# Queries and outputs in order of token modulo 16, and the third pattern first in a pair's last block

## The diff under test

Within each block of 512 tokens, the queries (`QT`), the attention output (in PSUM and in `VY`) and the SiLU gate (`T1`) are kept in the order (token modulo 16, token div 16). `queries_of` selects a piece's queries or outputs in that order: for the first pattern 16 runs of 8 elements, for the second 4 runs of 32, for the third one run of 32. Keys and values keep their order. VectorE reorders the queries as it evacuates their projection, ScalarE the gate, and VectorE puts the tokens back in order when it multiplies the second branch's projection into `M`. The distance table has 640 columns, in the orders of the three patterns. In a pair's last block (`b == 3`) the tasks run third, second, second, first, first pattern, where they ran second, second, third, first, first; `VL2` is loaded ahead of `VL1`.

```diff
...
@@ -87,8 +87,8 @@
 def task(n, i):
 
     hp, b = n // 4, n % 4
-    kind = "s3" if i == 2 else "s12"
-    a = ((4, 6, 0, 0, 2) if b == 3 else (0, 2, 0, 4, 6))[i]
+    kind = "s3" if i == (0 if b == 3 else 2) else "s12"
+    a = ((0, 4, 6, 0, 2) if b == 3 else (0, 2, 0, 4, 6))[i]
     return hp, kind, b, a
 
 
@@ -103,12 +103,20 @@
     for jq in range(4):
         j = 4 * b + jq
         q = slice(j * 128, (j + 1) * 128)
-        out.append((0, q, slice((j - 1) * 128, j * 128) if j else None, q, j - 1, j, slice(jq * 128, jq * 128 + 128)))
+        out.append((0, jq, slice((j - 1) * 128, j * 128) if j else None, q, j - 1, j))
     for r in range(4):
         q = slice(512 * b + r, 512 * (b + 1), 4)
-        out.append((1, q, slice(512 * (b - 1) + r, 512 * b, 4) if b else None, q, 4 * r + b - 1, 4 * r + b,
-                    slice(r, 512, 4)))
+        out.append((1, r, slice(512 * (b - 1) + r, 512 * b, 4) if b else None, q, 4 * r + b - 1, 4 * r + b))
     return out
+
+
+def queries_of(block, pat, u):
+
+    if pat == 0:
+        return block.rearrange("p (r j m) -> p j r m", r=16, j=4)[:, u, :, :]
+    if pat == 1:
+        return block.rearrange("p (k r m) -> p r k m", k=4, r=4)[:, u, :, :]
+    return block[:, u * 32:(u + 1) * 32]
 
 
 def weight_chunks(d):
@@ -272,21 +280,25 @@
             begin(("s", l, t), bank, bank + 1)
             qt, kt = m.QT[hp % 2], m.KT[hp % 2]
 
-            def both(cols, k, q):
+            def both(cols, k, pat, u):
                 for hh in range(2):
                     r = slice(hh * 64, hh * 64 + 64)
-                    ins = mm(ps[bank + hh][:, cols], kt[r, k], qt[r, q], True, True)
+                    q = queries_of(qt[r, 512 * b:512 * (b + 1)], pat, u)
+                    out = ps[bank + hh][:, cols]
+                    if pat < 2:
+                        out = out.rearrange("p (a m) -> p a m", a=(16, 4)[pat])
+                    ins = mm(out, kt[r, k], q, True, True)
                 return ins
 
             if kind == "s12":
                 for u in range(2):
-                    pat, q, kprev, kcur, _, _, _ = pieces(b)[a + u]
+                    pat, nq, kprev, kcur, _, _ = pieces(b)[a + u]
                     if kprev is not None:
-                        both(slice(u * 256, u * 256 + 128), kprev, q)
-                    ins = both(slice(u * 256 + 128, u * 256 + 256), kcur, q)
+                        both(slice(u * 256, u * 256 + 128), kprev, pat, nq)
+                    ins = both(slice(u * 256 + 128, u * 256 + 256), kcur, pat, nq)
             else:
                 for r in range(16):
-                    ins = both(slice(r * 32, (r + 1) * 32), slice(r, S, 16), slice(512 * b + r, 512 * (b + 1), 16))
+                    ins = both(slice(r * 32, (r + 1) * 32), slice(r, S, 16), 2, r)
             end(("s", l, t), ins)
 
         opened = set()
@@ -310,22 +322,25 @@
                 if key not in opened:
                     begin(key, ob)
 
-                def pv(vbuf, tile, pcols, ocols):
+                def pv(vbuf, tile, pcols, pat, u):
                     first = key not in opened
                     opened.add(key)
                     vst = vbuf[:, tile, 0:128] if hh == 0 else vbuf[:, tile, 64:192]
-                    return mm(ps[ob][:, ocols], vst, pt[:, hh, pcols], first, False)
+                    p = pt[:, hh, pcols]
+                    if pat < 2:
+                        p = p.rearrange("p (a m) -> p a m", a=(16, 4)[pat])
+                    return mm(queries_of(ps[ob], pat, u), vst, p, first, False)
 
                 if kind == "s12":
                     for u in range(2):
-                        pat, q, kprev, kcur, tprev, tcur, ocols = pieces(b)[a + u]
+                        pat, nq, kprev, kcur, tprev, tcur = pieces(b)[a + u]
                         vbuf = m.VL1 if pat else m.VL0[hp % 2]
                         if kprev is not None:
-                            pv(vbuf, tprev, slice(u * 256, u * 256 + 128), ocols)
-                        ins = pv(vbuf, tcur, slice(u * 256 + 128, u * 256 + 256), ocols)
+                            pv(vbuf, tprev, slice(u * 256, u * 256 + 128), pat, nq)
+                        ins = pv(vbuf, tcur, slice(u * 256 + 128, u * 256 + 256), pat, nq)
                 else:
                     for r in range(16):
-                        ins = pv(m.VL2, r, slice(r * 32, (r + 1) * 32), slice(r, 512, 16))
+                        ins = pv(m.VL2, r, slice(r * 32, (r + 1) * 32), 2, r)
                 end(("pv", l, t, hh), ins)
                 v.done[key] = v.groups
             v.done["oall", l, hp] = v.groups
@@ -573,10 +588,8 @@
         def mask_pair(hp, i):
 
             for hh, pat in ((0, 0), (0, 1), (1, 0), (1, 1), (0, 2), (1, 2))[2 * i:2 * i + 2]:
-                if pat < 2:
-                    ins = act(m.MK[hp % 2][:, hh, pat, :], m.DIST, AF.Exp, -SLOPES[2 * hp + hh] * (1, 4)[pat])
-                else:
-                    ins = act(m.MK3[hp % 2][:, hh, :], m.DIST[:, 128:256], AF.Exp, -SLOPES[2 * hp + hh] * 16)
+                out = m.MK[hp % 2][:, hh, pat, :] if pat < 2 else m.MK3[hp % 2][:, hh, :]
+                ins = act(out, m.DIST[:, pat * 256:min(pat * 256 + 256, 640)], AF.Exp, -SLOPES[2 * hp + hh] * (1, 4, 16)[pat])
             ins.then_inc(sem["mk"], 1)
 
         def masks(n):
@@ -633,7 +646,9 @@
                     eng.wait_ge(sem["evac"][v.bank["o", l, 31, 1]], v.evac["o", l, 31, 1])
                 else:
                     eng.wait_ge(sem["yb"], l * 32 + n * 4 + s - 3)
-                act(m.T1[k % 4], ps[bank][:, :], AF.Silu).then_inc(sem["evac"][bank], 1)
+
+                act(m.T1[k % 4].rearrange("p (r m) -> p r m", r=16), ps[bank].rearrange("p (m r) -> p r m", r=16),
+                    AF.Silu).then_inc(sem["evac"][bank], 1)
 
         def merge(name):
             for n in range(8):
@@ -794,8 +809,12 @@
     for l in range(NL):
         def qk(hp, w, s):
             bank = result(("qk", l, hp, w, s))
-            dst = (m.QT if w == 0 else m.KT)[hp % 2]
-            eng.tensor_copy(out=dst[:, s * 512:(s + 1) * 512], in_=ps[bank][:, :]).then_inc(sem["evac"][bank], 1)
+            if w == 0:
+
+                eng.tensor_copy(out=m.QT[hp % 2][:, s * 512:(s + 1) * 512].rearrange("p (r m) -> p r m", r=16),
+                                in_=ps[bank].rearrange("p (m r) -> p r m", r=16)).then_inc(sem["evac"][bank], 1)
+            else:
+                eng.tensor_copy(out=m.KT[hp % 2][:, s * 512:(s + 1) * 512], in_=ps[bank]).then_inc(sem["evac"][bank], 1)
 
         for ii in range(8):
             qk(0, ii % 2, ii // 2)
@@ -810,7 +829,7 @@
             k = ("s", l, t)
             eng.wait_ge(sem["evac"][v.bank[k]], v.evac[k])
             if kind == "s12":
-                mk = m.MK[hp % 2][:, :, pieces(b)[a][0], :].rearrange("p h (o c) -> p h o c", o=1).broadcast_to([128, 2, 2, 256])
+                mk = m.MK[hp % 2][:, :, a // 4, :].rearrange("p h (o c) -> p h o c", o=1).broadcast_to([128, 2, 2, 256])
                 p = m.PT[t % 4].rearrange("p h (a c) -> p h a c", a=2)
             else:
                 mk = m.MK3[hp % 2][:, :, 32 * b:32 * (b + 1)].rearrange("p h (o c) -> p h o c", o=1).broadcast_to([128, 2, 16, 32])
@@ -825,8 +844,7 @@
             for hh in range(2):
                 r = slice(hh * 64, hh * 64 + 64)
                 bank = result(("o", l, n, hh))
-                tt(m.VY[r, hp, b * 512:(b + 1) * 512], ps[bank][r, :], m.DD[r, :],
-                   ALU.mult).then_inc(sem["evac"][bank], 1)
+                tt(m.VY[r, hp, b * 512:(b + 1) * 512], ps[bank][r, :], m.DD[r, :], ALU.mult).then_inc(sem["evac"][bank], 1)
 
         def next_qk(n, w):
             if n < 28:
@@ -863,7 +881,10 @@
                 key = ("mb", l, n, s, "g")
                 eng.wait_ge(sem["evac"][v.bank[key]], v.evac[key])
                 bank = result(("mb", l, n, s, "p"))
-                tt(m.M[:, n, s * 512:(s + 1) * 512], ps[bank][:, :], t1, ALU.mult).then_inc(sem["evac"][bank], 1)
+
+                tt(m.M[:, n, s * 512:(s + 1) * 512].rearrange("p (m r) -> p m r", r=16),
+                   ps[bank].rearrange("p (r m) -> p m r", r=16), t1.rearrange("p (m r) -> p m r", r=16),
+                   ALU.mult).then_inc(sem["evac"][bank], 1)
 
         for g in range(8):
             bank = result(("ws", l, g))
@@ -1019,8 +1040,8 @@
         load_v1(0)
         for hp in range(1, 8):
             load_v0(hp)
+            load_v2(hp)
             load_v1(hp)
-            load_v2(hp)
 
         eng.wait_ge(sem["pe"], v.done["oall", l, 7])
         eng.dma_start(out=m.GVB, in_=d["gvb"][l]).then_inc(sem["gvb"], 16)
...
+    by_residue = lambda a, n: a.reshape(128, 128 // n, n).transpose(0, 2, 1).reshape(128, 128)
...
-        "dist": np.concatenate([prev, cur], axis=1).astype(np.float32),
+        "dist": np.concatenate([by_residue(prev, 16), by_residue(cur, 16), by_residue(prev, 4), by_residue(cur, 4), cur],
+                               axis=1).astype(np.float32),
```

(10 more changed lines are left out.)

## The computation

```python
def reference(x, ...):                       # x (8, 2048, 1024), 4 layers
    for layer in range(4):
        h = rmsnorm(x, g_norm[layer])
        a_u, a_v, a_gate, q, k, v, b_gate, gate_logits = split(h @ w_in[layer])
        y_a = chunked_spatial_gating(gelu(a_u), gelu(a_v), ...) * silu(a_gate)
        y_b = dilated_attention(q, k, v) * silu(b_gate)
        g_a, g_b = split(sigmoid(gate_logits))
        merged = g_a * (y_a @ w_proj_a[layer]) + g_b * (y_b @ w_proj_b[layer])
        x = x + merged @ w_out[layer]
    return rmsnorm(x, g_final)

def dilated_attention(q, k, v):              # 16 heads of 64
    # three patterns (window, dilation): (128, 1), (512, 4), (2048, 16).
    # In a pattern, query t attends to keys t - j*dilation, j = 0..window//dilation,
    # scores / 8 - slope[head] * (t - key), softmax; so the tokens fall into `dilation`
    # residue classes, each in blocks of 128 that see themselves and the block before.
    # The three outputs are summed, weighted by their softmax denominators.
```

## The kernel as it stood

| | |
|---|---|
| time, median of 3 runs | 3945.34 us (3935.06 to 3956.91) |
| profiled execution: its time / span of the slowest core | 3941.72 us / 3940.2 us |
| spans of the eight cores | 3911.1 to 3940.2 us |
| TensorE matmul busy | 3722.6 us (94%) |
| VectorE busy / ScalarE busy | 1715.1 us (44%) / 1680.7 us (43%) |
| chain that ended last | TensorE 89%, DMA 7%, VectorE 1%, ScalarE 1% |
| mean granted TensorE clock of the eight cores | 0.967 to 0.973 |

### Profiler output for the unedited kernel

One profiled execution on the slowest core, in us unless ns is written; L12 is line 12 of the kernel. 1 busy time (PEld: TensorE's weight loads), 2 busy tenths in 40 slices (PEclk: granted clock), 3 DMA queues, 4 the chain that ended last, 5 costly groups with the idle time before them and its releaser, 6 DMA issues.

```text
span 3940.2 us, 80742 instructions; the slowest of 8 cores (3911.1 to 3940.2 us)
## 1 busy us (share of the span) xinstructions
PE 3722.6 (94%) x31168; PEld 2217.0 (56%) x31168; DVE 1715.1 (44%) x2713; ACT 1680.7 (43%) x2573; POOL 184.3 (5%) x216
## 2 busy tenths in 40 slices
PE   5898899999989989999989998999999998999997
PEld 4666645644656664654466665474446666546444
DVE  3355522443545542254345553244343555224435
ACT  3366632521246662432225665252122666415213
POOL 0000000000000000000000000000010000000000
PEclk8999999999999989999999998999999999999999
DMA  5433223223452222322443322222254233232224
GB/s 136 93 74 82 53 33 43 36 29 49 80 111 61 61 63 35 41 33 33 59 105 75 76 61 52 36 38 33 33 66 117 61 75 73 33 43 34 33 33 118
DMA packets 443456, 236.16 MB, mean 60 GB/s; under 512 B 204624, under 2 KB 438480, under 8 KB 443088
## 3 DMA queue, kind: packets, MB, share of 16 engines
q0 software_dynamic: 216448, 109.07, 21.8%
q1 hardware_dynamic: 226640, 121.93, 10.8%
HBM read 306.48 MB, written 33.55 MB: 86 GB/s over the span
## 4 chain that ended last, share of the span: by engine, by line
PE 89%; DMA 7%; DVE 1%; ACT 1%; issue 1%; POOL 0%; SPq 0%; DVEq 0%; ACTq 0%; POOLq 0%
PE ps L170 88%; DMA arena<-vd 5%; DMA arena<-w_in 2%; ACT arena L508 1%; DVE arena L749 1%; PE ps L229 1%; DVE arena L724 0%; DMA arena<-x 0%; PE ps L502 0%; DMA out<-arena 0%; PE ps L402 0%; POOL arena L979 0%; DVE arena L896 0%; DVE arena L773 0%; SPq L984 0%
## 5 line engine op out<-in xcount | busy, mean ns | idle before, releaser
L170 PE MATMUL ps<-arena 128*128 128x512 bf16 (+5 forms) x30880 | 3675.9, 294 | 164.2 <-DMA arena<-vd 70.7
L170 PEld LDWEIGHTS ps<-arena 128*128 128x128 bf16 (+1 forms) x30880 | 2176.6, 111 | 1661.4 <-issue 407.6
L508 ACT ACTIVATE arena<-ps 128x512 bf16<-128x512 f32 (+3 forms) x1760 | 1300.8, 751 | 1987.8 <-PE ps L170 1924.1
L724 DVE TENSOR_TENSOR arena<-ps,arena 128x512 bf16<-128x512 f32 (+3 forms) x800 | 529.4, 673 | 938.4 <-PE ps L170 864.3
L724 DVE TENSOR_TENSOR arena<-arena 128x1024 bf16<-128x1024 bf16 (+2 forms) x1028 | 626.2, 622 | 439.6 <-ACT arena L508 420.7
L798 DVE CAST arena<-ps 128x512 bf16<-128x512 f32 x256 | 177.0, 692 | 523.0 <-PE ps L170 523.0
L508 ACT ACTIVATE arena<-arena 128x512 f32<-128x512 f32 (+4 forms) x528 | 263.5, 533 | 151.9 <-DVE arena L724 126.6
L979 POOL DMA_DIRECT2D arena<-w_in x144 | 126.2, 879 | 2482.6 <-PE ps L170 2378.1
L896 DVE SCALAR_TENSOR_TENSOR arena<-arena,ps 128x512 bf16<-128x512 bf16 x128 | 87.9, 687 | 67.3 <-ACT arena L508 67.3
L749 DVE SCALAR_TENSOR_TENSOR arena<-arena 128x512 bf16<-128x512 f32 (+1 forms) x160 | 107.6, 745 | 14.3 <-ACT arena L508 14.3
L767 DVE CAST arena<-ps 128x512 bf16<-128x512 f32 x64 | 43.8, 689 | 137.7 <-PE ps L170 137.7
(11 more groups left out here) (15 smaller groups left out, 84.0 us busy)
## 6 DMA issues: line engine op xcount, KB each, us to landing
arena<-w_in POOLq DMA_DIRECT2D x144, 512.0 KB, 7.3
arena<-vd SPq DMA_DIRECT2D x96, 768.0 KB, 9.8
vd<-arena SPq DMA_DIRECT2D x128, 192.0 KB, 2.0
arena<-w_o POOLq DMA_DIRECT2D x32, 512.0 KB, 5.7
arena<-x SPq DMA_DIRECT2D x16, 512.0 KB, 13.7
arena<-w_pb POOLq DMA_DIRECT2D x16, 512.0 KB, 5.6
arena<-w_pa POOLq DMA_DIRECT2D x16, 512.0 KB, 6.2
out<-arena SPq DMA_DIRECT2D x16, 512.0 KB, 6.4
```

The costliest lines, as they stand in the source:

```text
L170: return eng.matmul(out, lhsT=lhsT, rhs=rhs, start=start, stop=stop, skip_group_check=True)
L508: return eng.activation(out=out, in_=in_, func=func, scale=scale)
L724: return eng.tensor_tensor(out=out, in0=a, in1=b, op=op)
```

## On the chip

The edit saved 3.9% of the run time.

The change makes the kernel faster: the time is 0.9614 of the time before, 95% interval 0.9539 to 0.9688. On the 3945.34 us of before that is 3793 us (0.9614 x 3945.34), 152 us less.

A forecast was written before the change was run, and what follows sets the result against it. It took TensorE as the attention stage's limit, ScalarE and VectorE having slack. Savings of 135 us from matmuls and 15 from V waits, less 32, gave 118 us: 3825 us, range 3755 to 3895; faster by over 0.5% 0.87.

The forecast's parts named there:

- value products, 128x128: First and second patterns: 123 ns when writing every fourth PSUM word, 73 contiguous; 1,792 x 50 ns = 90 us saved.
- scores, 64x128: First and second patterns: 75 ns with every fourth query, 50 with contiguous ones; 1,792 x 25 ns = 45 us saved.
- third pattern, 128x32 and 64x32: Third pattern's 64x32 matmuls, 40 ns each, taken as held by their weight loads; nothing counted, 128x32 not mentioned.
- waits for V: Third pattern's V released about 4 us earlier and loaded first, second's needed 2 us later; 15 of 70.7 us saved.
- lost in the last pair and to waits on ScalarE: Taken off the gain: 17 us for the last pair, 15 us for ScalarE waits that shorter blocks expose elsewhere.
- Runs of 8: Not-faster case: first pattern's runs of 8 cost what second's stride of 4 did; the 135 us return, about 3955 us.
- The last pair: No projection fills gaps and the softmax already holds TensorE there, so its eighth of the gain, 17 us, is lost.
- The evacuations that reorder: Strided evacuations become slower but lie on engines with slack; no time counted for them.

## Review

### Why the prediction was right, and which of its terms were not

The forecast was 3825 us (3755 to 3895) and faster; the measured ratio makes it 3793 us. The main cause is the one it named: attention matmuls take less time when they read queries and write outputs in contiguous runs instead of every fourth or sixteenth column. With the order of queries and outputs alone, and tasks and loads as before, the kernel took 0.9621 (0.9593 to 0.9649) of the time before, against 0.9614 (0.9539 to 0.9688) for all of the change. The writes to PSUM are the larger half: contiguous writes alone gave 0.9768, contiguous reads alone 0.9866. The prediction's terms, each against its measurement (core 5, before 3919.2 us, after 3777.0 us):

| term | forecast, us | measured, us |
|---|---|---|
| value products, 128x128 | -90 | -87.8 |
| scores, 64x128 | -45 | -53.8 |
| third pattern, 128x32 and 64x32 | 0 | -29.6 and -10.1 |
| waits for V | -15 | +4.4 |
| lost in the last pair and to waits on ScalarE | +32 | +5.9 in waits on ScalarE; the last pair kept two thirds of the gain of the others |
| new waits on VectorE and for weights | 0 | +10.4 and +7.3 |

*The sizes of the strided matmuls.* These were read from stretches of 1.2 us, as busy time over count: 123 ns against 73 for value products and 75 against 50 for scores. Times the 1,792 products of each kind, they came within 2.2 us for the values and 8.8 us for the scores. Over the whole span the stride cost 52 ns for each value product (92.9 us over 1,792 with the writes changed alone) and 30 ns for each score (53.0 us with the reads changed alone), where the short rows gave 50 and 25: a row of 8 scores, rounded to 0.1 us, is uncertain by 6 ns for each. The pattern with the stride has to be told apart by its place in the program; the mean over all 128x128 of the span (418.4 us in 4,288) hides it.

*Runs of 8.* The way it could have ended otherwise was that the first pattern's pieces of 8 cost what the stride of 4 had cost. They cost nothing that the rows show: after the change its value products take 71 ns (73 before) and its scores 50 (50 before), and over the span the value products took 323.7 us with the new order alone, runs of 8 included, against 325.5 us where the first pattern still wrote contiguously and only the other writes had been changed. The Trainium skill, on the page "PSUM — Partial Sum Buffer" under "Specifications (TRN2)", says that PSUM has lines of 8 bytes and that any non-contiguous pattern slows a matmul considerably. The trace agrees for words 16 bytes apart (123 ns against 73) and differs for runs of 8 words, which are not contiguous as a whole and take 71 ns; here the measurement decides.

*The third pattern: a step that failed.* The prediction took its scores of 32 columns for held by the loading of their weights, did not mention its value products, and counted nothing for either. The weight loads are as many and of the same shapes in both kernels, and yet a 128x32 product went from 153.4/4096 = 37.5 ns to 123.8/4096 = 30.2 ns when its writes became contiguous, also with the writes changed alone (123.6 us), and a 64x32 score from 39.1 to 36.6 ns with its reads alone (150.0 us). So the write stride did bind the values, and the read stride a little the scores: the groups fell by 39.7 us that the forecast lacked. The rows before bore the hint: 123 ns for 128 strided columns is 0.96 ns for each, and 32 columns at that rate take 31 ns, most of the 37.5.

*The waits for V: the other step that failed.* The prediction let the third pattern's load, issued earlier and first, be in time, and the second's come about 2 us less late. The first load is no faster for being first. In the first layer its issue is at 192.50 us (197.15 before, so it was released earlier, as forecast), right behind two weight loads at 191.73, and TensorE waits for it until 206.43; the second pattern's load ends 14.03 us after its issue. Before, the third's load, second in the queue, took 13.81 us (197.15 to 210.96). The three views of this place, after: issues on the V queue (line 1034 loads the third pattern's V, 1028 the second's), the weight loads, and TensorE (start us, us, what; idle before):

```profile
192.50 0.53 SPq L1034 DMA_DIRECT2D arena<-vd  x1
194.65 4.57 SPq L1028 DMA_DIRECT2D arena<-vd  x1
```

```profile
191.73 1.75 POOL L1000 DMA_DIRECT2D arena<-w_in  x2 [56.30 <-PE ps L178]
```

```profile
206.43 1.55 PE L178 MATMUL ps<-arena 128*128 128x32 bf16 x40 [4.18 <-DMA arena<-vd]
208.92 3.27 PE L178 MATMUL ps<-arena 128*128 128x128 bf16 x26 [0.94 <-DMA arena<-vd]
```

What seems to hold the loads is the company of the weights, which are asked for at every other pair. The DMA views of two pair boundaries of after, at 180:222 with weight loads and at 230:260 without (issues, KB each, median us to landing):

```profile
arena<-vd SPq DMA_DIRECT2D x3, 768.0 KB, 13.7
arena<-w_in POOLq DMA_DIRECT2D x2, 512.0 KB, 10.2
```

```profile
arena<-vd SPq DMA_DIRECT2D x3, 768.0 KB, 6.7
```

At the second boundary TensorE doesn't wait for V at all. A kernel with the weight loads moved away from the boundary wasn't tried, so that the weights are the cause is read from the trace and not shown by a run. The new schedule does have a worth: with strides as before it took 25.0 us off the waits for V and gave 0.9944. In the full change it cuts them too, from the 77.6 us of the order alone to 64.1, but steps are shorter: 8 steps took 87.71 us from one late V to that of two pairs on (211.20 to 298.91) and take 76.94 us now (208.92 to 285.86). And together with the new order it brings a wait of its own, 10.4 us in 28 places, once in each pair but the last of every layer, for VectorE's evacuation of the projected queries (line 814); with the order alone there is no such wait, and with the schedule alone it was 0.3 us. Whether the schedule adds anything on top of the order can't be told: 0.9614 and 0.9621 lie within each other's intervals, and what it takes off the waits for V (13.5 us) comes back in others (10.4 on VectorE, 5.0 for weights and on ScalarE), so that all of TensorE's waits are 217.6 us with the order alone and 219.9 with the full change.

*The last pair.* The prediction let it gain nothing, as the softmax seemed to hold it there. The chain that ended last shows, in the first layer, three exponentials that held TensorE in its steps, before and then after (start us, us, what):

```profile
473.76 1.01 ACT arena L508
...
484.06 1.01 ACT arena L508
...
493.89 1.01 ACT arena L508
```

```profile
441.10 1.01 ACT arena L523
...
450.44 1.01 ACT arena L523
...
459.43 1.01 ACT arena L523
```

Two steps took 20.13 us and take 18.33, so 0.90 us less in each, against (87.71 - 76.94)/8 = 1.35 us in other pairs, whose steps hold the waits for V too. TensorE's busy time fell about as much here as there, by 1.43 us a step (16.94 to 14.08 us in the two) against 1.48, but its idle time in the two steps grew from 3.19 to 4.25 us. The steps still shortened because the chain passes through TensorE between the exponentials: its pieces there were 8.83 and 6.72 us and are 6.23 and 5.82. The deduction of 17 us should have been about 0.45 us x 16 steps = 7 us.

*How the sum closes.* The terms of the table add up to 153.3 us, 11 us more than the span gave. Groups are too generous a measure: the busy times of two shapes overlap where one follows the other (before, all groups add up to 3876.0 us, while TensorE was busy for 3718.7). TensorE's busy time as a whole, each moment counted once, fell by 172.8 us (3718.7 to 3545.8), and its idle time, the rest of the span, grew by 30.6 (200.5 to 231.2), of which the waits named above are 29.3; together that is the 142.2 us of the span.

The errors partly cancel: the third pattern's 39.7 us were missed, and some 26 us too much were taken off for ScalarE, while the waits came to some 37 us more than forecast (4.4 + 15 for V, 10.4 and 7.3). With the waits as forecast, the other terms would have come to about 190 us instead of 118, so that the forecast lies within 32 us of the measured time is in part luck. The evacuations that reorder, which the prediction took for slower but harmless, weren't slower: 692 ns for the queries as for the keys.

### What to carry to other kernels

Where matmuls of one shape come in several access patterns, split the shape by pattern in short stretches of the trace: the busy time for each then prices the stride, before any code is written. Take enough matmuls that the rounding of a row doesn't matter. Reorder an axis once, at an evacuation that has to be done anyway, so that every later matmul reads and writes in runs; the order need not be contiguous for all, as runs of 8 were enough here. When TensorE gets faster, look at the loads that were barely late: part of the gain comes back there. Here the late ones were those issued beside weight loads.

### What the runs showed of the hardware

- In this kernel a matmul's strided write to PSUM cost more than a strided read from SBUF, at every fourth element for both: 128 columns of 4-byte words 16 bytes apart took 123 ns against 73 for contiguous ones, 128 columns of 2-byte queries 8 bytes apart 75 against 50 (52 and 30 ns more for each matmul over the whole span).
- Runs of 8 elements cost nothing that could be measured: 128 columns written in runs of 8 words, 128 bytes apart, took 71 ns, and 128 queries read in runs of 8 took 50.
- A stride of 8 bytes in the read is already a cost. The Trainium skill's page "SBUF — State Buffer", in the note on cachelines under "Door 1: The DMA port swizzle", lets 2-byte data stride within 16 bytes at full bandwidth, with two accesses to a line; with four queries' distance there are two in a line, and the measurement differs: with contiguous reads alone, the scores fell by 53.0 us.
- Evacuations didn't mind the stride. VectorE's reordering cast of 128x512 from PSUM, reading words 64 bytes apart, takes as long as the plain one; the groups that hold the reordered gate on ScalarE (597 ns before, 598 after) and the reordering multiply on VectorE (691 both times) didn't change either. The groups of after, core 5, queries (reordered, line 814) and keys (plain, line 817):

```profile
L817 DVE CAST arena<-ps 128x512 bf16<-128x512 f32 x128 | 88.5, 692 | 58.9 <-PE ps L178 55.8
L814 DVE CAST arena<-ps 128x512 bf16<-128x512 f32 x128 | 88.5, 692 | 323.0 <-PE ps L178 323.0
```
